# The modulation rows of a two-layer decoder: layer 0's in the first stage, layer 1's inside layer 0's gate stage, in four column groups

## The diff under test

`stage_ada` makes the first six rows only, in unrolled code instead of a loop. The conditioning vectors are padded with zeros to 32 columns. Four chunks of a row go to four groups of 32 output partitions of one bank, one group beside the other, and two such steps add up; VectorE copies the 128 x 1024 partial sums to SBUF, a matmul with the constant `fold` adds the four groups, and VectorE adds the bias. The rows' banks alternate.

The other six rows are made in `stage_gates` of layer 0, one row to a turn of the loop (a pair of blocks): four matmuls after each of the first four groups of one-hots of the first block, two folds in the second block. ScalarE copies the partial sums and the folded rows. The rows take two of the eight banks, so the one-hot products have six. SyncE loads the weights through the ring, the first 8 slots before the stage starts; the weights of a later turn, and the biases, come after a wait for the stores of the turned expert rows (`all_here`). After the loop come biases, 32 transposes, the columns and the store of the rows.

```diff
+        CGROUPS = 4
+        KSTEPS = KC // CGROUPS
+        rows_of_cgroup = lambda j: slice(NS_TOK * j, NS_TOK * (j + 1))
+        def ada_partial(pe, bank, cond, slot_of, h, step, last_use):
+            for j in range(CGROUPS):
+                k = CGROUPS * step + j
+                mm = pe.matmul(ps[rows_of_cgroup(j), bank, :], cond[:, k], slot_of(k)[:, h * 512:(h + 1) * 512],
+                               start=(step == 0), stop=(step == KSTEPS - 1), skip_group_check=True)
+                if last_use:
+                    mm.then_inc(used, 1)
+            return mm
         def stage_ada():
-            G6 = 12
+            G6 = 6
...
-                with e.Fori(0, G6 // 2) as i:
-                    for u in range(2):
-                        e.wait_ge(row_done, i * 2 + (u + 1))
-                        for k in range(KC):
-                            n = u * RING + k
-                            e.wait_ge(ring.landed[k], i * 32 + 16 * (u + 1))
-                            for h in range(2):
-                                mm = e.matmul(ps[0:NSEQ, 2 * u + h, :], condT[:, k, :],
-                                              ring_buf[:, k, h * 512:(h + 1) * 512], start=(k == 0), stop=(k == KC - 1))
-                            mm.then_inc(used, 1)
+                for n in range(G6):
+                    if n >= 2:
+                        e.wait_ge(*parts_done(n - 1))
+                    for step in range(KSTEPS):
+                        for k in range(CGROUPS * step, CGROUPS * (step + 1)):
+                            e.wait_ge(ring.landed[k], 16 * (n + 1))
+                        for h in range(2):
+                            mm = ada_partial(e, 2 * (n % 2) + h, cond, lambda k: ring_buf[:, k], h, step, h == 1)
+                    if n:
+                        fold(n - 1)
+                fold(G6 - 1)
...
-        def stage_gates(l):
+        def stage_gates(l, turner):
...
+            GBANKS = 6 if ada else 8
+            bank_of = lambda u, q: (8 * u + q) % GBANKS
+            since = lambda u, q: 8 if not ada else 6 if 8 * u + q >= GBANKS or 8 * u + q in (4, 5) else 4
...
+                def modulation(i, u, q):
+                    slot = lambda k: ring_buf[:, (ring_base[0] + k) % RING]
+                    if u == 0 and q < 2 * KSTEPS:
+                        h, step = divmod(q, KSTEPS)
+                        if step == 0:
+                            e.wait_ge(*rows_done(i * 2 + (h + 1)))
+                        if h == 0:
+                            for k in range(CGROUPS * step, CGROUPS * (step + 1)):
+                                n = ring_base[0] + k
+                                e.wait_ge(ring.landed[n % RING], i * 16 + 16 * (n // RING + 1))
+                        mm = ada_partial(e, 6 + h, cond, slot, h, step, h == 1)
+                        if h == 0 and step == KSTEPS - 1:
+                            mm.then_inc(parts_ps.sem, 1)
+                    if u == 1 and q in (1, 2):
+                        h = q - 1
+                        e.wait_ge(*parts_done(i * 2 + (h + 1)))
+                        o = ps[0:NS_TOK, 6 + h, :]
+                        e.matmul(o, K["fold"], parts[:, h], start=True, stop=True).then_inc(rows_ps.sem, 1)
...
-                        e.wait_ge(*g_out(g + 1))
+                        e.wait_ge(*g_out(g + (9 - since(u, q))))
                         for k in range(4):
-                            mm = e.matmul(ps[:, q, k * NK:(k + 1) * NK], oh1[:, q % OHB, k], oh2[:, q % OHB, k], start=True, stop=True)
+                            mm = e.matmul(ps[:, bank_of(u, q), k * NK:(k + 1) * NK], oh1[:, q % OHB, k], oh2[:, q % OHB, k], start=True, stop=True)
                         mm.then_inc(oh_read.sem, 1)
+                        if ada:
+                            modulation(i, u, q)
...
+                        if ada and u == 0 and q in (3, 5):
+                            h = (q - 3) // 2
+                            if h:
+                                e.wait_ge(used, i * RING + (used_base + RING))
+                            else:
+                                e.wait_ge(*parts_ps(i + 1))
+                            e.activation(parts[:, h], ps[:, 6 + h, :], ACT.Copy).then_inc(parts_done.sem, 1)
+                        if ada and u == 1 and q in (3, 4):
+                            h = q - 3
+                            e.wait_ge(*rows_ps(i * 2 + (h + 1)))
+                            e.activation(rows[0:NSEQ, bass.ds(i * D + h * 512, 512)], ps[0:NSEQ, 6 + h, :], ACT.Copy).then_inc(rows_done.sem, 1)
...
+                if ada:
+                    for j in range(RING):
+                        n = ring_n + j
+                        e.wait_ge(used, n - RING + 1)
+                        e.dma_start(ring_buf[:, n % RING, :], d["ada_w"][G6 * RING + j]).then_inc(ring.landed[n % RING], 16)
                 e.wait_ge(stage_over, 4 * here)
...
+                if ada:
+                    turner.all_here(e)
+                    e.dma_start(bias[0:NSEQ], d["ada_b"][:, G6 * D:].broadcast_to([NSEQ, G6 * D])).then_inc(bias_in.sem, 16)
+                    with e.Fori(1, G6) as i:
+                        rows_in(i)
```

More of the change, by code:

```diff
@@ L408, in halves @@
             return a.rearrange("p (h n) -> p h n", h=2)
+        CGROUPS = 4
[9 more added lines that the diff above has]
+            return mm
         def stage_ada():
             A = Arena(arena_buf, arena_w)
-            G6 = 12
+            G6 = 6
             rows, bias = A(G6 * D), A(G6 * D)
             cT = A(KC, NSEQ)
-            condT = A(KC, NSEQ)
+            cond = A(KC, NS_TOK)
+            parts = A(2, D)
             base = reserve(G6 * RING)
-            c_in, bias_in, cond_ready = mark("u_turn_in0", 16).sem, sem("ada_bias_in"), mark("u_copied", 1).sem
+            c_in, bias_in, cond_ready = mark("u_turn_in0", 16).sem, mark("ada_bias_io", 32).sem, mark("u_copied", 2).sem
             row_done, rows_saved = sem("mod_row_done"), bias_in
-            colT_ps, colT_done = mark("u_turn_ps", 2).sem, mark("u_turned", 4).sem
+            colT_ps, colT_done = mark("u_turn_ps", 1).sem, mark("u_turned", 2).sem
+            parts_done, rows_ps = mark("q_var__ada_parts", G6), mark("qT_ps__ada_rows_ps", G6)
             def sp(e):
@@ L424, in sp @@
                 e.dma_start(cT, d["cT"]).then_inc(c_in, 16)
[L425 to L429, removed]
+                for n in range(G6 * RING):
+                    ring.load(e, d["ada_w"][n])
+                    if n == RING - 1:
+                        for t, np_ in TILES:
+                            e.dma_start(x[0:np_, t, :], d["x"][t * P:t * P + np_, :]).then_inc(x_in, 16)
             def pool(e):
-                e.dma_start(bias[0:NSEQ], d["ada_b"].broadcast_to([NSEQ, G6 * D])).then_inc(bias_in, 16)
-                e.wait_ge(row_done, G6 + 2)
-                e.dma_start(d["mod"], rows[0:NSEQ]).then_inc(rows_saved, 16)
+                e.dma_start(bias[0:NSEQ], d["ada_b"][:, 0:G6 * D].broadcast_to([NSEQ, G6 * D])).then_inc(bias_in, 16)
+                e.wait_ge(row_done, G6)
+                e.dma_start(d["mod"][:, 0:G6 * D], rows[0:NSEQ]).then_inc(rows_saved, 16)
                 e.wait_ge(rows_saved, 32)
@@ L439, in act @@
                 e.wait_ge(c_in, 16)
-                e.activation(condT, cT, ACT.Silu).then_inc(cond_ready, 1)
+                e.wait_ge(cond_ready, 1)
+                e.activation(cond[:, :, 0:NSEQ], cT, ACT.Silu).then_inc(cond_ready, 1)
             def pe(e):
-                e.wait_ge(cond_ready, 1)
-                with e.Fori(0, G6 // 2) as i:
-                    for u in range(2):
-                        e.wait_ge(row_done, i * 2 + (u + 1))
-                        for k in range(KC):
-                            n = u * RING + k
-                            e.wait_ge(ring.landed[k], i * 32 + 16 * (u + 1))
-                            for h in range(2):
-                                mm = e.matmul(ps[0:NSEQ, 2 * u + h, :], condT[:, k, :],
-                                              ring_buf[:, k, h * 512:(h + 1) * 512], start=(k == 0), stop=(k == KC - 1))
-                            mm.then_inc(used, 1)
@@ L454, in pe, with fold @@
-                ring.taken = G6 * RING
[L456 to L464, removed]
+                def fold(n):
+                    e.wait_ge(*parts_done(n + 1))
+                    if n >= 2:
+                        e.wait_ge(row_done, n - 1)
+                    for h in range(2):
+                        mm = e.matmul(ps[0:NS_TOK, 4 + 2 * (n % 2) + h, :], K["fold"], parts[:, n % 2, h * 512:(h + 1) * 512], start=True, stop=True)
+                    mm.then_inc(rows_ps.sem, 1)
@@ new lines, in pe @@
+                e.wait_ge(cond_ready, 2)
+                e.wait_ge(con_in, 16)
+                for n in range(G6):
+                    if n >= 2:
+                        e.wait_ge(*parts_done(n - 1))
+                    for step in range(KSTEPS):
```

(119 more changed lines are left out.)

## What the kernel has to compute

```python
cond = jax.nn.silu(c)                       # c: 9 sequences x 1024
for l in range(DEPTH):                      # 2 layers
    mod = (cond @ p['ada_w'][l] + p['ada_b'][l])[:, None, :]     # ada_w[l]: 1024 x 6144, f32
    shift1, scale1, gate1, shift2, scale2, gate2 = jnp.split(mod, 6, axis=-1)
    hm = x * (1 + scale1) + shift1
    out = gla_mixer(hm, ...) if l % 2 == 0 else mla_mixer(hm, ...)
    x = layer_norm(ALPHA * x + gate1 * out, ...)
    hf = x * (1 + scale2) + shift2
    ffn = peer(hf, ...)                     # top 16 of 16384 experts in each of 8 heads
    x = layer_norm(ALPHA * x + gate2 * ffn, ...)
```

## Where the time went without the edit

| | before |
|---|---|
| time, median of 3 (lowest to highest) | 4510.28 us (4506.12 to 4514.22) |
| the profiled execution's own time | 4513.37 us |
| span of the profile | 4511.7 us |
| TensorE busy | 3894.4 us (86%) |
| VectorE busy | 3112.5 us (69%) |
| ScalarE busy | 1356.9 us (30%) |
| GpSimd busy | 1335.6 us (30%) |
| DMA, mean over the span | 1151.27 MB, 255 GB/s |
| chain that ended last, by engine | TensorE 68%, DMA 9%, VectorE 8%, ScalarE 5% |

### Its profile

The page is one execution under the profiler, slowest core; times in us unless marked ns, Lnnn a source line. Parts: engine busy times, 40 slices in busy tenths (PEclk is TensorE's granted clock), DMA queues, the critical chain, the costliest instruction groups (busy, mean ns, idle before and its releaser), DMA issues.

```text
span 4511.7 us, 59892 instructions
## 1 busy us (share of the span) xinstructions
PE 3894.4 (86%) x19469; PEld 3126.2 (69%) x19469; DVE 3112.5 (69%) x6648; ACT 1356.9 (30%) x2240; POOL 1335.6 (30%) x1346
## 2 busy tenths in 40 slices
PE   8999867956999999999677865789569999999994
PEld 1354424445999999999535632344469999999993
DVE  0143655887788888888745631568977888888886
ACT  0030003348333333333111110133573333333331
POOL 0000001148233333433210023111672333334332
PEclk9999789979999999999887986899799999999997
DMA  9778685544888988899566677745458889888883
GB/s 315 257 251 280 191 300 174 186 156 181 290 302 309 309 305 312 301 308 311 189 212 202 212 259 261 249 170 175 170 203 294 311 302 309 308 307 310 302 297 125
DMA packets 482306, 1151.27 MB, mean 255 GB/s; under 512 B 45302, under 2 KB 252167, under 8 KB 478832
## 3 DMA queue, kind: packets, MB, share of 16 engines
q1 hardware_dynamic: 274898, 673.13, 43.2%
q0 software_dynamic: 101984, 366.93, 23.8%
q10 hardware_dynamic: 105296, 109.71, 7.3%
HBM read 952.50 MB, written 197.09 MB: 255 GB/s over the span
## 4 chain that ended last, share of the span: by engine, by line
PE 68%; DMA 9%; DVE 8%; ACT 5%; issue 4%; SPq 3%; POOL 2%; POOLq 1%; ACTq 0%; DVEq 0%
PE ps L1552 23%; PE ps L1571 17%; PE ps L274 6%; PE ps L1568 6%; DMA arena<-in_peer_uT 4%; PE ps L451 3%; DMA x<-in_peer_uT 2%; PE ps L253 2%; ACT arena L1470 2%; POOL arena L1419 1%; PE ps L1993 1%; PE ps L740 1%; SPq L348 1%; ACT arena L1460 1%; PE ps L286 1%
## 5 line engine op out<-in xcount | busy, mean ns | idle before, releaser
L1552 PE MATMUL ps<-h_parts_d,u_parts_d 128*128 128x384 f32 x6144 | 1078.7, 335 | 10.8 <-issue 10.8
L1552 PEld LDWEIGHTS ps<-h_parts_d,u_parts_d 128*128 128x128 f32 x6144 | 1069.1, 188 | 11.4 <-issue 11.4
L1571 PE MATMUL ps<-a_parts_d,v_parts_d 128*128 128x384 f32 x4608 | 809.0, 334 | 0.0
L1571 PEld LDWEIGHTS ps<-a_parts_d,v_parts_d 128*128 128x128 f32 x4608 | 799.7, 188 | 0.0
L274 PE MATMUL ps<-ring,hT 128*128 128x512 f32 (+1 forms) x1344 | 601.7, 606 | 24.5 <-DMA ring<-in_gla_wo 13.5
L1607 ACT ACTIVATE v_parts_d<-ring 128x1024 fp32r<-128x1024 f32 x256 | 249.9, 1047 | 940.3 <-PE ps L1571 940.3
L274 PEld LDWEIGHTS ps<-ring,hT 128*128 128x128 f32 (+1 forms) x1344 | 241.2, 183 | 377.6 <-issue 373.6
L1675 POOL DMA_INDIRECT arena<-in_peer_v,arena x256 | 242.9, 949 | 542.0 <-DVE ps L1744 533.3
L1675 POOL DMA_INDIRECT hT<-u_rows,arena x256 | 291.8, 1140 | 368.5 <-DVE hT L1727 324.5
L1706 DVE TENSOR_TENSOR u_parts_d<-ring,u_parts_d 128x1024 fp32r<-128x1024 f32 x256 | 313.3, 1224 | 104.3 <-ACT u_parts_d L1605 103.6
L1675 POOL DMA_INDIRECT x<-in_peer_v,arena x64 | 224.1, 3501 | 430.9 <-DVE arena L1744 413.5
(11 more groups left out here) (292 smaller groups left out, 4523.7 us busy)
## 6 DMA issues: line engine op xcount, KB each, us to landing
ring<-in_peer_uT SPq DMA_DIRECT2D x256, 512.0 KB, 6.9
ring<-in_peer_v SPq DMA_DIRECT2D x256, 512.0 KB, 7.2
arena<-in_peer_uT SPq DMA_DIRECT2D x186, 512.0 KB, 5.5
u_rows<-arena SPq DMA_DIRECT2D x440, 128.0 KB, 4.1
ring<-in_ada_w SPq DMA_DIRECT2D x96, 512.0 KB, 4.7
gates_dense<-arena ACTq DMA_DIRECT2D x24, 2048.0 KB, 6.3
x<-gates_dense ACTq DMA_DIRECT2D x64, 768.0 KB, 12.9
u_rows<-arena SPq DMA_DIRECT2D x76, 512.0 KB, 6.3
```

The lines of the kernel that those rows point to most:

```text
L1552: mm = e.matmul(ps[:, tt % 2, 0:ND], w[:, m], hR[:, v, k], start=(k == 0 and n == 0), stop=(k == KC - 1 and n == 2))
L1571: mm = e.matmul(ps[:, 4 + m % 2, 0:ND], w[:, rows], aR[:, v, tt], start=begins, stop=ends)
```

## On the chip

Run time went down by 1.8%.

| | before | after |
|---|---|---|
| time, median (lowest to highest) | 4508.74 us (4506.12 to 4514.22) | 4430.09 us (4423.70 to 4431.61) |
| ratio, 95% interval | | 0.9821 (0.9804 to 0.9838) |
| the profiled execution's own time | 4513.37 us | 4430.24 us |
| span of the profile | 4511.7 us | 4428.6 us |
| TensorE busy | 3894.4 us | 3800.0 us |

What follows compares the result with a forecast made beforehand. The first stage was taken as bound by TensorE, becoming DMA-bound with the change. From 4510 us, minus 94 there, plus 21 in layer 0's gate stage, it forecast about 4437 us, range 4414 to 4465.

Steps and rivals of the forecast that it cites:

- 94 there: First stage and its store: six rows dropped, the rest in column groups, gain about 94 us, 3 of them from the store.
- less than half the time per record from another stage: Column groups in sampled attention took 0.21 us a record against 0.44, so a first-stage row needs at most 7 us of TensorE.
- DMA-bound and end near 91 us: First stage: weight loads would set its time, 76 us from about 10 us plus 5 us, ending near 91 instead of 182.5.
- the 367 assumed: First stage: DMA rate in GB/s, as moved from 15 to 60 us before, at which about 28 MB take 76 us.
- the prediction's way to a slower kernel: Gate stage: column groups run one after another, 109 us over six pairs against 85 gained, 4534 us; slower given 0.03.
- 21 us: Layer 0's gate stage: price of the six rows made there, 18 us on pairs and 3 at the end.
- the 18 us: Gate stage: 3 us on each of six pairs, from ScalarE's four copies (2.4 us) and TensorE's 4 to 8 us more.
- The end of the stage was put at 3 us: End of layer 0's gate stage: 3 us for biases, columns and store.

## Afterwards

### Why the prediction was right

**The main cause.** The first stage lost six of twelve rows, and a row there cost 13.73 us of TensorE (32 matmul records at 0.43 us) before, and still 12.35 us in column groups, with its 4.2 MB of loads to wait for. The stage's rows were ready 89.4 us sooner (store at 93.20 instead of 182.56 us), and the store, half as large and waited for, took 5.73 instead of 9.34 us. With the next stage's first matmul that makes 93.4 us. The prediction put 94 there (a first stage that ends 91 us sooner, and 3 for the store). With the six rows moved but made by plain matmuls in the first stage the kernel took 4434.5 us, 74.6 under before; with the column groups in the first stage but all twelve rows kept there it took 4493.9 us, 15.1 under before. It is the move that counts.

**The column groups, in the first stage.** The prediction took less than half the time per record from another stage, said that the stage would turn DMA-bound and end near 91 us. It did: TensorE waited 46.2 us for loads, and the store started at 93.20. From 8 to 90 us the DMA moved 357 GB/s instead of the 367 assumed; on 28 MB that is an estimated 2 us, by which the end came later. What the prediction did not say is that for six rows the groups are worth little here: plain matmuls stored theirs at 95.5 us, because TensorE needs hardly longer for a row (13.73 us) than a row in groups took with its loads (12.35).

**The column groups, in the gate stage.** Here they decide. At a granted clock of 1.00 a step of eight records took 1.06 us in groups (trace of the change) and 3.55 us one after another, 3.35 times as long. The Trainium skill, "TensorE: Matmul & The Clock Gate", section "Measured speedup vs the span model", has 2.38 times for three column tiles; this trace agrees in kind, with 3.35 for four. With a row's eight chunks added up one after another in the gate stage, a pair of blocks grew from 25.04 to 33.25 us and the kernel took 4482.7 us, 52.6 us more than the change. That was the prediction's way to a slower kernel: groups that run one after another, priced at 109 us in that stage, with all of their time added to the pairs. Made to happen, it took 49 us on the pairs on top of the 14 that the rows cost anyway, 63 in all. TensorE had been idle for 7.1 us of a pair of 23.84, which the price of 109 left out. Even so the kernel was faster than before (4482.7 against 4509.0 us). As the groups do run side by side, the condition did not arise.

**The price in the gate stage: the mis-sized term.** The prediction gave 21 us, 18 of them as 3 us on each of six pairs, because four copies would fill ScalarE's slack and TensorE's 4 to 8 us more would lie in the same chain. Measured: 14.3 us from the stage's start to the experts' first matmul (177.8 against 163.5 us without rows). A pair grew by 1.2 us, 7.1 us between the first and the last store of the table. The step that was mis-sized is the 18 us: TensorE did 5.1 us more per pair, but inside the 7.1 us in which it had stood idle, so its work did not join the chain of waits. With six banks and no rows the pair was 24.02 us against 23.83 with eight, and with the rows but without five sixths of their loads it stayed at 25.05 us; so neither the banks by themselves nor the loads make the 1.2 us. What remains is the work on ScalarE, busy 23.48 us of 25.04 and alone on the chain of waits there: its four copies, 2.5 us by their own lengths, overflow a slack of 2.0 us. That they are all of the 1.2 us is argued, as no run took them away by themselves.

**What the prediction had nearly left out.** The end of the stage was put at 3 us and the start at nothing; they cost 4.2 and 2.9. This helped the total by luck: the pairs came out 11 us cheaper than the 18, the two ends 4 us dearer than the 3, so the sum of 21 was only 7 us above the 14.3. At the start TensorE waits until ScalarE has made the conditioning vectors again, from an input that is loaded only once the stage has begun (timeline of the change; start, duration):

```profile
880.30 1.28 ACT L1551 ACT_TABLE_LOAD   x1 [8.88 <-DMA arena<-in_cT]
881.59 0.27 ACT L1551 ACTIVATE arena<-arena 128x72 f32<-128x72 f32 x1
882.21 2.07 PE L1481 MATMUL ps<-arena 128*128 128x128 f32 x8 [5.29 <-DVE arena L1535]
```

The vectors end at 881.86 and the first product starts at 882.21 us, 3.4 us into the stage; before it started 2.3 us in. (The profile names VectorE's L1535, whose eight instructions end just then; but the product needs only the first four, as it did before, and the kernel with plain matmuls in the first stage has the same 0.35 us behind the vectors, 885.78 and 886.13.) The other 1.8 us of the 2.9 lie in the first block: from 882.21 to 895.03 us the chain is TensorE's alone, with the row's four steps (1.87 us, then 0.99 each) between the products. At the end the last store of the table landed in 10.23 instead of 6.32 us. The chain there:

```profile
1036.25 10.23 DMA gates_dense<-arena
1049.19 2.76 ACT h_parts_d L1797
1051.97 3.37 DVE h_parts_d L1925
1055.34 1.23 issue
1056.57 3.54 PE ps L1688 x10
```

So 94.3 us gained up to the gate stage and 14.2 given back make 80.1 by the traces at the experts' start; the medians differ by 78.7, within the few us by which executions differ behind it.

### What to carry to other kernels

Work that depends on nothing but an early input is cheapest where another stage leaves both the DMA and the needed engine idle: there six rows cost 14 us, at the head of the kernel 93. Before making an operation shorter, look at what comes next: matmul records that took 0.18 us instead of 0.44 gained 15 us on twelve rows, since a row with its loads took 12.35 us where TensorE had needed 13.73. And price an addition by the engine that ends the others' waits: TensorE's 5.1 us more per pair fell into its 7.1 idle us and did not show, while 9.4 us more per pair were left when the chunks were added up one after another and the gap was full.

### What the runs showed of the hardware

TensorE's granted clock fell when the column groups let it wait. Before, in the first stage, it was 1.00 throughout, and so it was with six rows by plain matmuls, where TensorE did not wait. In the change it went up and down within a row, which takes two steps of 16 records. The very first step left out, six steps came behind other matmuls or a wait of at most 1.6 us; five of them ran at 1.00, and one, behind a slow step, at 0.58. The other five came after waits of 4.1 to 9.5 us for loads, at 0.50 to 0.53. Here a step after a wait of 1.48 us, and the last step, after one of 4.64 us:

```profile
18.17:20.19 2.02, 1.92 (x16) 0.47 (x16) 0.00 (x0) 0.00 (x0) 0.00 (x0) 1.00 1.01 404
...
84.00:87.64 3.64, 3.64 (x17) 0.99 (x18) 0.00 (x0) 0.00 (x0) 0.00 (x0) 0.50 0.97 393
```

0.50 is the lower of its two levels, 1.2 of 2.4 GHz. The step took 3.64 us instead of 1.92. The slow step is the one that lies on the chain of the ring, so it may eat up to 1.7 us a row of what the groups give there; no run had the groups at the full clock in that stage. In the gate stage the clock was 0.50 in the first steps, up to 886 us, and 1.00 in the pairs behind.

The 2 MB store behind the last block landed in 6.31 us in the two kernels without layer 1's rows and in 6.32 us before, and in 10.23 us both in the change and with the chunks added up one after another, 10.37 us with plain matmuls in the first stage. In these three a 216 KB store of the rows, from nine partitions, is issued 1.3 to 1.4 us ahead of it. Meanwhile the DMA moved 236 and then 191 GB/s in the change, against 330 without it. That the small store is the cause was not tried by itself.
